# The decay work of a chunked delta-rule scan, cut into three parts between the solved-row copies

### What is the reference?

```python
lower = where(tri_strict, einsum("bhnid,bhnjd->bhnij", k_beta, k) * decay, 0.0)
sol = triangular_solve(eye + lower, rhs, left_side=True, lower=True, unit_diagonal=True)
attn_intra = einsum("bhnid,bhnjd->bhnij", q, k) * decay
q_dec = q * exp(g)[..., None]
def step(state, inp):
    u_i, w_i, q_i, k_i, a_i, gl = inp
    v_new = u_i - einsum("bhid,bhde->bhie", w_i, state)
    o_i = einsum("bhid,bhde->bhie", q_i, state) + einsum("bhij,bhje->bhie", a_i, v_new)
    state = state * gl[..., None, None] + einsum("bhid,bhie->bhde", k_i, v_new)
    return state, o_i
```

### What was edited?

ScalarE no longer does both decay matrices of round i + 2 behind round i. In round i it does the work for round i + 1 in three parts: forward decay matrix behind the copy of block 0, row decays behind block 1, backward decay matrix behind block 2 (in round 0 each part stands one block later). GpSimd multiplies both directions' keys by the row decays first and then both directions' queries, where it took each direction's keys and queries in turn. VectorE's last product with the decay matrix (`weighted(i, 1, 1, 1)`) moves from the end of a round to the start of the next, between the two halves of `less_carried`, and the second half moves behind the first copy of solved rows. No arithmetic is added or left out.

```diff
@@ ScalarE
                     nc.scalar.copy(yv[i % 2][0][rows, :], ps[rows, b, :]).then_inc(drained[b], 1)
-                    if s == (2 if i == 0 else 0) and i + 1 < NT:
-                        row_decay(i + 1)
-                    if i == 0 and s < 2:
-                        decay(1, s)
+                    if i + 1 < NT:
+                        step = s - 1 if i == 0 else s
+                        if step == 0:
+                            decay(i + 1, 0)
+                        if step == 1:
+                            row_decay(i + 1)
+                        if step == 2:
+                            decay(i + 1, 1)
                     if i == NT - 1 and s != 2:
                         n = 2 * (s - s // 3)
                         out_squares(n, i - 3 + n // 2)
                         out_squares(n + 1, i - 3 + n // 2)
-                if i + 2 < NT:
-                    for d in range(2):
-                        decay(i + 2, d)
@@ GpSimd
-            def decayed_queries(i):
+            def key_rows(i):
                 for d in both:
                     pool.wait_ge(gdn_rexp, 2 * i + d + 1)
                     t = tile_of(d, i)
...
                                 wait_full(pool, G_GDN, GDN_AT[("kS", i - 1, c, x)])
+                    G.tensor_tensor(KdT[d], QdT[(i + 2) % 3][d], KTall[:, :, t * P:(t + 1) * P], ALU.mult).then_inc(gdn_keys, 1)
+
+            def decayed_queries(i):
+                for d in both:
+                    pool.wait_ge(gdn_rexp, 2 * i + d + 1)
+                    t = tile_of(d, i)
                     if i > 0:
-                        G.tensor_tensor(KdT[d], QdT[(i + 2) % 3][d], KTall[:, :, t * P:(t + 1) * P], ALU.mult
-                                        ).then_inc(gdn_keys, 1)
                         pool.wait_ge(gdn_keys, 2 * (i - 1) + d + 1)
...
                 if i + 1 < NT:
+                    key_rows(i + 1)
                     decayed_queries(i + 1)
                     clear(i + 1)
@@ VectorE
                 if i > 0:
                     less_carried(i, 0)
+                    weighted(i, 1, 1, 1)
+                second_drain(i, 0)
+                if i > 0:
                     less_carried(i, 1)
-                second_drain(i, 0)
...
                 weighted(i + 1, 1, 0, 1)
                 weighted(i + 1, 1, 1, 0)
-                weighted(i + 1, 1, 1, 1)
```

### What does the profiler show before the change?

One profiled execution on the slowest core, in us unless ns is written; L12 is line 12 of the kernel. 1 busy time (PEld: TensorE's weight loads), 2 busy tenths in 40 slices (PEclk: granted clock), 3 DMA queues, 4 the chain that ended last, 5 costly groups with the idle time before them and its releaser, 6 DMA issues. The chain is left out here.

```text
span 2737.1 us, 36590 instructions
## 1 busy us (share of the span) xinstructions
PE 2615.3 (96%) x14362; PEld 2075.1 (76%) x14362; DVE 1776.9 (65%) x2694; ACT 926.4 (34%) x1610; POOL 558.9 (20%) x277
## 2 busy tenths in 40 slices
PE   7999997889989999899999999999998999999998
PEld 5875556776458888788879888876896888887787
DVE  5894984335376776999865533434358666666987
ACT  4344453222144545433331212213224232323332
POOL 1212634331000001433301121216400000003330
PEclk9999996559989999999999999999999999999999
DMA  4012032114023334533322222225412322225331
GB/s 159 31 63 73 24 124 78 63 48 147 24 85 112 104 112 150 197 105 108 115 81 63 68 77 82 72 94 171 162 47 81 89 77 85 86 80 204 108 123 62
DMA packets 195337, 262.28 MB, mean 96 GB/s; under 512 B 16480, under 2 KB 122336, under 8 KB 194784
## 3 DMA queue, kind: packets, MB, share of 16 engines
q1 hardware_dynamic: 195168, 259.95, 28.4%
HBM read 196.80 MB, written 61.93 MB: 95 GB/s over the span
## 5 line engine op out<-in xcount | busy, mean ns | idle before, releaser
L1421 PE MATMUL ps<-gl_t,gl_slot 128*128 128x512 f32 x1056 | 244.7, 391 | 2.4 <-DVE gl_t L4069 2.4
L1429 PE MATMUL ps<-b_hi,a_hi 128*128 128x512 f32 x592 | 231.7, 391 | 9.8 <-DVE sb L3713 7.7
L1421 PEld LDWEIGHTS ps<-gl_t,gl_slot 128*128 128x128 f32 x1056 | 199.4, 189 | 44.3 <-DVE gl_t L4069 2.8
L2841 POOL TENSOR_TENSOR s_raw<-ff_raw 128x1024 f32<-128x1024 f32 x2 | 5.0, 2502 | 955.0 <-DMA ff_raw<-hid_rows 512.9
L3713 DVE TENSOR_TENSOR sb<-sb,ps 128x512 f32<-128x512 f32 x272 | 173.7, 682 | 33.2 <-PE ps L1429 33.2
L1421 PE MATMUL ps<-gl_b,gl_slot 128*128 128x512 f32 x768 | 181.8, 395 | 3.9 <-DVE gl_slot L4101 3.9
L1421 PE MATMUL ps<-ff_t,slot 128*128 128x512 f32 x768 | 179.1, 393 | 4.4 <-DVE ff_t L3367 4.4
L1421 PE MATMUL ps<-H_hi,tw_hi 128*128 128x512 f32 x448 | 175.6, 392 | 0.0
L1421 PE MATMUL ps<-H_rest,tw_hi 128*128 128x512 f32 x448 | 174.4, 389 | 0.0
L1421 PE MATMUL ps<-H_hi,tw_lo 128*128 128x512 f32 x448 | 174.3, 389 | 0.0
L1421 PEld LDWEIGHTS ps<-gl_b,gl_slot 128*128 128x128 f32 x768 | 146.3, 191 | 35.4 <-DVE gl_slot L4101 2.4
(11 more groups left out here) (475 smaller groups left out, 6080.3 us busy)
## 6 DMA issues: line engine op xcount, KB each, us to landing
wraw<-in_w_ff SPq DMA_DIRECT2D x16, 1024.0 KB, 6.0
ff_raw<-ff_rows SPq DMA_DIRECT2D x8, 2048.0 KB, 8.1
slab_raw<-in_w_ff SPq DMA_DIRECT2D x16, 1024.0 KB, 5.2
ff_rows<-quad SPq DMA_DIRECT2D x61, 256.0 KB, 2.0
traw<-in_w_in SPq DMA_DIRECT2D x28, 512.0 KB, 4.3
wq_raw<-in_w_in SPq DMA_DIRECT2D x6, 2048.0 KB, 8.5
wraw<-in_w_gate SPq DMA_DIRECT2D x22, 512.0 KB, 3.9
wraw<-in_w_up SPq DMA_DIRECT2D x22, 512.0 KB, 5.2
```

The source lines that it names most:

```text
L1421: mm = nc.tensor.matmul(out_ap, stationary(a, k), moving(c, k), start=(k == 0 and n == 0), stop=(k == kts - 1 and n == 2))
L1429: mm = nc.tensor.matmul(out_ap, stationary(a, k), moving(c, k), start=(fresh and k == 0 and n == 0), stop=(k == 1 and n == 2), skip_group_ ...
L2841: G.tensor_tensor(s1, s3, a22, ALU.add).then_inc(dn_as, 1)
```

### How fast was the old version?

| | before |
|---|---|
| median of 3 runs | 2743.45 us (2742.26 to 2744.46) |
| the profiled execution: time, span | 2738.87 us, 2737.1 us |
| TensorE matmul busy | 2615.3 us, 96% |
| VectorE busy | 1776.9 us, 65% |
| ScalarE busy | 926.4 us, 34% |
| GpSimd busy | 558.9 us, 20% |

### What happened to the run time?

The kernel now needs 3.4% less time.

The change took the kernel from a median of 2743.95 us to 2648.82 us (four runs of each, 2647.48 to 2659.78 after); the ratio is 0.9662, with a 95% interval of 0.9635 to 0.9689. That is 95 us less. One of the four runs after took 2659.78 us at a mean granted clock of 0.984, the other three 2647.48 to 2649.65 us at 0.988 to 0.990. The profiled execution took 2647.99 us, and its span is 2646.2 us, 90.9 us less than the span before.

What follows compares the result with a forecast made beforehand. TensorE was taken to set the pace in the scan. Gaps alone gave about 27 us; full-clock rounds gave 82 less, up to 90 with round 1's gap, taken as 75: 2668 us, range 2646 to 2714.

Steps and rivals of the forecast that it cites:

- The wait behind ScalarE: Before the first correction TensorE waits 3.1 us for ScalarE's copy of block 0, 8.0 us in round 1; should go.
- ScalarE's parts fit between two copies: In each round ScalarE's decay parts, some 2.5 us each, were to fit between two copies.
- The rival that only these gaps go: In the scan the idle gaps go but the clock falls as before: about 2717 us; no separate chance given.
- The clock: Larger term: scan matmuls after long gaps run at half clock; six rounds at 20.7 us save 82, up to 90 us.
- The 15 us that it took off for one or two falls of the clock: Allowance in the scan: clock may still fall in one or two rounds, so 75 us taken, not up to 90.
- The step that failed: Before the first solve: clock stays at 1.00 from 621 us through 1.0 us gaps; moving one product shortens each by 0.6 us.
- The way to a slower kernel: A part waits for GpSimd's argument, delaying the next copy 3 us each round, clock low: about 2760 us; slower 0.02.

### Why was the prediction right, and where one step failed?

**The main cause.** The kernel became 95 us faster mainly because TensorE now keeps its full clock, 2.4 GHz, through the scan. Before, it idled twice in each of rounds 1 to 6, 3.1 us until ScalarE had copied the first solved rows (8.0 us in round 1) and 1.0 us until VectorE had taken the carried part off, and the granted clock over the scan was 0.65. Now the first wait is gone, the second is 0.45 us, and the clock is 1.00. Of the 90 us that the traced scan lost, 25 are idle time that went away, and 65 are the same matmuls in less busy time, 130.7 us instead of 195.3. Two runs show that the clock is a cause of its own. With some of ScalarE's work put back ahead of the first copy in rounds 1 to 6, and nothing else changed, waits of 24.7 us in all brought back the whole 95 us by the median (2745.1 us, ratio 1.0003, ten runs of 2726 to 2756 us). With the waits of the kernel before left as they were and filled with matmuls of no use, the kernel took 2714.0 us instead of 2741.9: more work and no shorter wait, and still 28 us faster.

**The wait behind ScalarE.** The prediction put idle time of about 27 us at stake, by 3.1 us in five rounds, 8 us in one and 0.6 us in six; idle time fell by 25.4 us. That ScalarE's parts fit between two copies held too: no correction of rounds 1 to 7 waits for ScalarE after the change. The rival that only these gaps go, with the clock as low as before (2717 us), is ruled out by the clock of 1.00.

**The clock.** The prediction took the 26.7 us from round 6 to round 7, of which 12 ran at half clock, and made of them 20.7 us for a round at full clock; from six such rounds and round 1's gap it summed up to 90 us. A round now takes 20.5 us and the span fell by 90.9 us. That the two rounds agree so closely is in part luck. A round at full clock that keeps its gap of 1.0 us takes 21.1 us, as the kernel with ScalarE's new order alone shows in two rounds. Work at half clock does not take quite twice as long (a first correction 1.98 us against 1.15), so taking off half of the 12 us was too much, and the gap that became shorter by 0.55 us made up for it. The 15 us that it took off for one or two falls of the clock were not needed in three of the four runs, and so it said 2668 us, 19 us too much, inside its range of 2646 to 2714.

**The step that failed** was to call the gaps of 1.0 us before the solve harmless, since the clock had stayed up through two of them at the end of the scan. VectorE's move was so priced at 0.6 us a round, some 4 us in all. The trace before held a sign against it. In round 2 the clock fell at about 453.5 us, behind the gap of 1.0 us that ended at 451.85 us and before the long one began at 454.3 us (the granted clock is the third number from the end):

```profile
452.00:454.00 2.00, 2.00 (x48) 1.91 (x44) 1.10 (x3) 0.35 (x2) 2.00 (x2) 0.88 0.04 8
```

With ScalarE's new order alone, and those gaps left at 1.0 us, the kernel took 2684.6 us and scattered from 2661 to 2700, as the clock fell behind some of them. On top of ScalarE's order the other moves are worth 36 us by the medians and 28 by the ratios (0.9763 against 0.9662), where some 4 were forecast. Most of this seems to be VectorE's: with ScalarE's order and VectorE's move, but GpSimd's old order, the kernel took 2658.1 us. The parts add up to less than the whole: ScalarE's order alone gave 57 us, VectorE's and GpSimd's moves alone 17 us, and all together 95. As long as gaps of one kind are left that let the clock fall, cutting the others gives only a part. The prediction set 15 us aside for falls that might stay, but named no cause for them; the gaps of 1.0 us were one.

**The way to a slower kernel** was that a part waits for GpSimd's arguments and holds up the next copy. It did not happen: in the traced rounds 1 to 7 the copies of blocks 0 to 3 follow their solves within about 0.1 us, but for one at 0.3 us.

**GpSimd's order** of keys and queries has no measured share in the rounds: with the old order put back alone the kernel took 2658.1 us (ratio 0.9689, 0.9660 to 0.9717, against 0.9662, 0.9635 to 0.9689), and in rounds 1 to 6 its clock stayed full and its pace was nearly the same (123.1 us from the first solve of round 1 to that of round 7, against 122.6). Its trace has one fall of the clock at the end of the scan, for some 20 us, that the trace of the changed kernel has not; whether the order has to do with it is open.

### What carries over to other kernels?

Where the granted clock dips in a stretch of small matmuls, price an idle gap of TensorE not by its length but by the matmuls that run at half clock behind it: here gaps of 3.6 us in five rounds and of 6.3 us in one cost some 95 us, or 16 us each. Look at every gap of a round, the short ones too, and judge a cure by the clock that is left when all of them are cut, since cutting one kind alone may give only a part of the gain. A quick test of such a reading is to fill the gap with matmuls of no use: if the kernel gets faster, the clock was the cost.

### What did the runs show of the hardware that was not expected?

A gap of about 1 us was enough to make the clock fall, but not each time. In the traces of the two kernels that had such gaps and no long ones from round 1 on, the fall came behind 6 of 16 of them (0.95 to 1.27 us long, two close together counted once), mostly 2 to 3 us after TensorE was busy again. Longer gaps passed too: the changed kernel had 1.5 and 1.3 us close together in round 1 and 0.95 us in round 7, and no fall. Behind gaps of 0.37 to 0.57 us it came in none of the three kernels traced with these alone in rounds 2 to 6. The Trainium skill, on the page "TensorE: Matmul & The Clock Gate", section "A second HAM failure mode: psum-queue depth-cycling", tells of another kernel whose TensorE idled for short moments between groups of matmuls so often that its clock swung between its two levels. The traces here agree in kind: with ScalarE's new order alone, where gaps of about 1 us were left, the clock swung between 1.00 and 0.50, and in the changed kernel, with 0.45 us, it stayed at 1.00 through rounds 2 to 6.

Once down, the clock did not come back as soon as TensorE was busy without a break: in the kernel before it stayed at 0.50 through 28 us of unbroken work, and in its last low spell it came back after some 14 us.

```profile
571.00:599.00 28.00, 28.00 (x292) 24.02 (x292) 10.18 (x18) 4.03 (x8) 8.38 (x7) 0.50 0.24 75
```

What decides between the two was not tried and stays open, and so does why the kernel with VectorE's and GpSimd's moves alone had mostly the shorter spells.
